# x passed transposed as well, a first block in halves, and nine matmuls on zeros

## What was changed

x is also passed as `x_cols`, of 128 partitions by 32 chunks by 256 tokens, and is loaded in eleven pieces into `xT`. The transposes of x on TensorE are gone, and h_hi and h_lo are made from `xT`. The first weight block comes in two halves issued by ScalarE, and its splits and matmuls go by halves. Nine matmuls on zeros stand at the beginning of TensorE's program. x in rows is still loaded, for the squares: later than before, and its squares and the rotary tables are made later.

```diff
+XT_PIECES = ((0, 1), (1, 2), (2, 4), (4, 6), (6, 8), (8, 12), (12, 16), (16, 20), (20, 24), (24, 28), (28, KC))
+XT_AT = {0: (5,), 2: (6,), 4: (7,), 6: (8,), 8: (9,), 10: (10,)}
+X_AT = range(10, 26, 2)
+SQUARES_AT = range(13, 29, 2)
+SPINS = 9
...
-            sp.dma_start(ident[:], ident_c).then_inc(ident_loaded, 16)
-            load_x(0)
+            load_xT(0)
             sp.dma_start(norm_w[:], norm_cols).then_inc(norm_loaded, 16)
+            load_xT(1)
...
-                    if p.n0 == 0 and b % 2 == 0 and b // 2 + 1 < DM // GRP:
-                        load_x(b // 2 + 1)
-                    if p.n0 == 0 and b == 14:
-                        load_tables()
+                    if p.n0 == 0:
+                        if b in (1, 2, 3):
+                            load_xT(b + 1)
+                        for k in XT_AT.get(b - 4, ()):
+                            load_xT(k)
+                        if b == 5:
+                            sp.dma_start(ident[:], ident_c).then_inc(ident_loaded, 16)
+                        if b in X_AT:
+                            load_x((b - X_AT[0]) // 2)
+                        if b == 17:
+                            load_tables()
...
+            for j in range(2):
+                nc.scalar.dma_start(raw[:, 0, j], w_in_ab[j * P:(j + 1) * P, A_K:A_K + GRP]) \
+                    .then_inc(half_loaded[j], 16)
+            def split_hi_first():
+                for j, done in enumerate((half_w_hi, hi_ready)):
+                    act.wait_ge(xT_loaded[j], 16)
+                    nc.scalar.activation(h_hi[:, j], xT[:, j], ACT.Copy, scale=norm_w[:, 0, j:j + 1]) \
+                        .then_inc((half_h_hi, first_hi)[j], 1)
+                    act.wait_ge(half_loaded[j], 16)
+                    nc.scalar.activation(w_hi[:, 0, j], raw[:, 0, j], ACT.Copy).then_inc(done, 1)
...
-                if 14 <= b < 22:
+                if b in SQUARES_AT:
...
-            pe.wait_ge(ident_loaded, 16)
-            for m in range(FIRST_AHEAD):
-                first_x(m)
+            pe.wait_ge(spin_set, 1)
+            for _ in range(SPINS):
+                nc.tensor.matmul(proj[1][1][:], spin[:, 0:P], spin[:], start=True, stop=True)
+            def first_block():
+                for j in range(2):
+                    tiles = [(proj[0][t][:], slice(t * P, (t + 1) * P)) for t in range(TT)]
+                    pe.wait_ge((half_h_hi, first_hi)[j], 1)
+                    pe.wait_ge((half_w_hi, hi_ready)[j], 1)
+                    for dst, toks in tiles:
+                        nc.tensor.matmul(dst, h_hi[:, j, toks], w_hi[:, 0, j], start=j == 0, stop=False)
+                    pe.wait_ge((half_h_lo, first_split)[j], 1)
+                    for dst, toks in tiles:
+                        nc.tensor.matmul(dst, h_lo[:, j, toks], w_hi[:, 0, j], start=False, stop=False)
+                    pe.wait_ge((half_w_lo, lo_ready)[j], 1)
+                    for dst, toks in tiles:
+                        last = nc.tensor.matmul(dst, h_hi[:, j, toks], w_lo[:, 0, j], start=False, stop=False)
+                last.then_inc(block_done, 1)
...
-                    product(p, b)
-                    if p.n0 == 0 and b + FIRST_AHEAD < KC // 2:
-                        first_x(b + FIRST_AHEAD)
+                    if p.n0 == 0 and b == 0:
+                        first_block()
+                    else:
+                        product(p, b)
```

More of the change, by code:

```diff
@@ L219, in inverses_after, with build @@
     return h + 1 if kind in "AB" else 2 * (h + 1) - 32
-def build(nc, x, w_in_ab, w_out_ab, w_in_c, w_out_c, norm_cols, q_norm, k_norm, final_w, bias_b, sinks,
+def build(nc, x, x_cols, w_in_ab, w_out_ab, w_in_c, w_out_c, norm_cols, q_norm, k_norm, final_w, bias_b, sinks,
           ident_c, cos_c, sin_c, neg_dist_c, slopes_c, out):
@@ L286, in build @@
         warm, _ = place("warm", [P, 1], F32)
-        x_in, _ = place("x_in", [P, TT, DM], F32, at=y_at)
+        xT, _ = place("xT", [P, KC, SEQ], F32, at=y_at)
+        x_in, _ = place("x_in", [P, TT, DM], F32, at=y_at + KC * SEQ * 4)
+        spin, _ = place("spin", [P, GRP], F32R, at=p_at)
         x_fin, _ = place("x_fin", [P, TT, DM], F32, at=h_at)
@@ L302, in build @@
         x_ps = ctx.enter_context(nc.psum_tensor("x_ps", [P, 2, SEQ], F32))
-        first_ps = [x_ps, sc_ps, tr_ps, o_ps]
         def sem(name):
@@ L309, in build @@
         x_loaded = [sem(f"x_loaded{k}") for k in range(DM // GRP)]
+        xT_loaded = [sem(f"xT_loaded{k}") for k in range(len(XT_PIECES))]
+        half_loaded = [sem("half_loaded0"), sem("half_loaded1")]
         ident_loaded = sem("ident_loaded")
@@ L325, in build @@
         drained = [sem("drained0"), sem("drained1")]
-        first_filled = sem("first_filled")
+        spin_set = sem("spin_set")
+        half_w_hi = sem("half_w_hi")
+        half_w_lo = sem("half_w_lo")
+        half_h_hi = sem("half_h_hi")
+        half_h_lo = sem("half_h_lo")
         first_hi = sem("first_hi")
@@ L373, in load_x, with load_xT @@
                 sp.dma_start(x_in[:, :, cols], x_rows[:, :, cols]).then_inc(x_loaded[k], 16)
-            sp.dma_start(ident[:], ident_c).then_inc(ident_loaded, 16)
-            load_x(0)
+            def load_xT(k):
+                first, last_k = XT_PIECES[k]
+                sp.dma_start(xT[:, first:last_k], x_cols[:, first:last_k]).then_inc(xT_loaded[k], 16)
+            load_xT(0)
             sp.dma_start(norm_w[:], norm_cols).then_inc(norm_loaded, 16)
+            load_xT(1)
             def load_tables():
@@ L408, in body @@
                     src = w[c * 2 * P:(c + 1) * 2 * P, bass.ds(col + step * p.i, GRP)]
-                    sp.dma_start(raw[:, b % RING], src.rearrange("(j p) n -> p j n", p=P)) \
-                        .then_inc(raw_loaded[b % RING], 16)
-                    if p.n0 == 0 and b % 2 == 0 and b // 2 + 1 < DM // GRP:
-                        load_x(b // 2 + 1)
-                    if p.n0 == 0 and b == 14:
-                        load_tables()
+                    if not (p.n0 == 0 and b == 0):
+                        sp.dma_start(raw[:, b % RING], src.rearrange("(j p) n -> p j n", p=P)) \
+                            .then_inc(raw_loaded[b % RING], 16)
+                    if p.n0 == 0:
[9 more added lines that the diff above has]
+                            load_tables()
                     if p.side == "B" and b in (2, 7, 12, 17):
@@ L484, in _ @@
         def _(act):
-            def split_hi_first(n):
-                act.wait_ge(raw_loaded[n], 16)
-                nc.scalar.activation(w_hi[:, n], raw[:, n], ACT.Copy).then_inc(hi_ready, 1)
+            for j in range(2):
[8 more added lines that the diff above has]
+                    nc.scalar.activation(w_hi[:, 0, j], raw[:, 0, j], ACT.Copy).then_inc(done, 1)
             def first_x(m):
-                act.wait_ge(first_filled, m + 1)
+                for k, (first, last_k) in enumerate(XT_PIECES):
+                    if first == 2 * m:
+                        act.wait_ge(xT_loaded[k], 16)
                 for j in range(2):
                     k = 2 * m + j
-                    last = nc.scalar.activation(h_hi[:, k], first_ps[m % 4][:, j], ACT.Copy, scale=norm_w[:, 0, k:k + 1])
+                    last = nc.scalar.activation(h_hi[:, k], xT[:, k], ACT.Copy, scale=norm_w[:, 0, k:k + 1])
                 last.then_inc(first_hi, 1)
@@ L503, in split_hi_at @@
                     act.wait_ge(block_done, n - RING + 1)
-                act.wait_ge(raw_loaded[slot], 16 * (p.n * (NB // RING) + (b + AHEAD) // RING + 1))
+                act.wait_ge(raw_loaded[slot], 16 * (p.n * (NB // RING) + (b + AHEAD) // RING + (slot > 0)))
                 nc.scalar.activation(w_hi[:, slot], raw[:, slot], ACT.Copy).then_inc(hi_ready, 1)
@@ L524, in _ @@
             act.wait_ge(norm_loaded, 16)
[L525 to L528, removed]
+            split_hi_first()
+            first_x(1)
+            act.wait_ge(raw_loaded[1], 16)
+            nc.scalar.activation(w_hi[:, 1], raw[:, 1], ACT.Copy).then_inc(hi_ready, 1)
             def body(p):
@@ L628, in first_x, with split_lo_first @@
                     k = 2 * m + j
-                    last = nc.vector.scalar_tensor_tensor(h_lo[:, k], first_ps[m % 4][:, j], norm_w[:, 0, k:k + 1],
+                    last = nc.vector.scalar_tensor_tensor(h_lo[:, k], xT[:, k], norm_w[:, 0, k:k + 1],
                                                           h_hi[:, k].bitcast(F32), ALU.mult, ALU.subtract)
                 last.then_inc(first_split, 1)
+            def split_lo_first():
+                for j in range(2):
+                    dve.wait_ge((half_h_hi, first_hi)[j], 1)
+                    nc.vector.scalar_tensor_tensor(h_lo[:, j], xT[:, j], norm_w[:, 0, j:j + 1],
+                                                   h_hi[:, j].bitcast(F32), ALU.mult, ALU.subtract) \
+                        .then_inc((half_h_lo, first_split)[j], 1)
+                    dve.wait_ge((half_w_hi, hi_ready)[j], 1)
```

(24 more changed lines are left out.)

## The computation

```python
def rms_norm(x, w):
    xf = x.astype(jnp.float32)
    y = xf * lax.rsqrt(jnp.mean(xf * xf, axis=-1, keepdims=True) + NORM_EPS)
    return (y * w.astype(jnp.float32)).astype(x.dtype)
...
for layer in range(DEPTH):
    h = rms_norm(x, norm_w[layer])
    if layer % 2 == 0:
        z = h @ w_in_ab[e]
        qa, ka, va, qb, kb, vb, gate = split_cols(z, [A_Q, A_KV, A_KV, B_W, B_W, B_W, AB_WIDTH])
        ...                                    # global and neighbourhood attention
        x = x + y @ w_out_ab[e]
    else:
        ...                                    # windowed attention
return rms_norm(x, final_norm_w)
```

## Baseline

| what | value |
|---|---|
| time, three executions | 2909.68, 2910.92, 2909.67 us |
| median | 2909.68 us |
| span of the profiled execution | 2908.6 us |
| TensorE matmuls, busy | 2883.2 us (99%) |
| VectorE, busy | 1608.9 us (55%) |
| ScalarE, busy | 1341.6 us (46%) |
| mean DMA rate over the span | 189 GB/s |
| DMA rate, 8 to 20 us | 372 to 407 GB/s |
| VectorE making a low part (128x1024) | 1225 ns |
| ScalarE's copy of a high part (128x1024) | 1059 ns |
| splits of h, two chunks: ScalarE, VectorE | 0.84, 0.88 us |

### Profiler output for the unedited kernel

The page is one execution under the profiler, slowest core; times in us unless marked ns, Lnnn a source line. Parts: engine busy times, 40 slices in busy tenths (PEclk is TensorE's granted clock), DMA queues, the critical chain, the costliest instruction groups (busy, mean ns, idle before and its releaser), DMA issues.

```text
span 2908.6 us, 38523 instructions
## 1 busy us (share of the span) xinstructions
PE 2883.2 (99%) x13368; PEld 2395.5 (82%) x13368; DVE 1608.9 (55%) x1931; ACT 1341.6 (46%) x1737; POOL 15.5 (1%) x13
## 2 busy tenths in 40 slices
PE   8999999999999999999999999999999999999997
PEld 7888888888888888888888888888888888888886
DVE  6655666545545455455555545556554655565554
ACT  5444554544444444444444444545544455543333
POOL 0000000000000000000000000000000000000000
PEclk9999999999999999999999999999999999999999
DMA  7665555556565565556656666555556555575554
GB/s 242 195 190 172 173 174 174 172 188 192 181 200 178 188 198 175 192 198 218 216 203 207 204 193 181 168 178 168 180 180 191 171 172 177 173 258 190 194 195 166
DMA packets 285523, 550.20 MB, mean 189 GB/s; under 512 B 17360, under 2 KB 22352, under 8 KB 285392
## 3 DMA queue, kind: packets, MB, share of 16 engines
q1 hardware_dynamic: 285392, 548.47, 59.0%
HBM read 540.02 MB, written 8.39 MB: 189 GB/s over the span
## 4 chain that ended last, share of the span: by engine, by line
PE 55%; issue 44%; DVE 1%; ACT 0%; DMA 0%; SPq 0%; POOLq 0%; POOL 0%; ACTq 0%; DVEq 0%
PE proj L926 17%; PE proj L928 17%; PE proj L927 17%; PE x_ps L968 1%; PE tr_ps L992 0%; PE o_ps L928 0%; PE sc_ps L928 0%; PE o_ps L927 0%; PE o_ps L926 0%; PE sc_ps L927 0%; PE sc_ps L926 0%; DVE w_lo L620 0%; PE o_ps L1002 0%; DMA raw<-in_w_in_ab 0%; ACT x_fin L609 0%
## 5 line engine op out<-in xcount | busy, mean ns | idle before, releaser
L620 DVE TENSOR_TENSOR w_lo<-raw,w_hi 128x1024 fp32r<-128x1024 f32 x990 | 1212.5, 1225 | 1111.2 <-ACT w_hi L505 1105.7
L505 ACT ACTIVATE w_hi<-raw 128x1024 fp32r<-128x1024 f32 x990 | 1048.1, 1059 | 926.0 <-PE proj L928 804.8
L926 PE MATMUL proj<-w_hi,h_hi 128*128 128x512 f32 x2944 | 1165.7, 396 | 4.6 <-DVE w_lo L645 4.1
L928 PE MATMUL proj<-w_hi,h_lo 128*128 128x512 f32 x2944 | 1149.6, 390 | 0.0
L927 PE MATMUL proj<-w_lo,h_hi 128*128 128x512 f32 x2944 | 1147.7, 390 | 0.0
L928 PEld LDWEIGHTS proj<-w_hi,h_lo 128*128 128x128 f32 x2944 | 553.1, 188 | 118.9
L926 PEld LDWEIGHTS proj<-w_hi,h_hi 128*128 128x128 f32 x2944 | 553.8, 188 | 113.4 <-DVE w_lo L645 4.5
L927 PEld LDWEIGHTS proj<-w_lo,h_hi 128*128 128x128 f32 x2944 | 554.4, 188 | 108.3
L926 PE MATMUL proj<-w_hi,y_hi 128*128 128x512 f32 x1024 | 401.5, 392 | 0.0
L928 PE MATMUL proj<-w_hi,y_lo 128*128 128x512 f32 x1024 | 398.9, 390 | 0.0
L927 PE MATMUL proj<-w_lo,y_hi 128*128 128x512 f32 x1024 | 398.6, 389 | 0.0
(11 more groups left out here) (119 smaller groups left out, 1101.8 us busy)
## 6 DMA issues: line engine op xcount, KB each, us to landing
raw<-in_w_in_ab SPq DMA_DIRECT2D x416, 512.0 KB, 3.5
raw<-in_w_in_c SPq DMA_DIRECT2D x320, 512.0 KB, 3.7
raw<-in_w_out_ab SPq DMA_DIRECT2D x128, 512.0 KB, 3.4
raw<-in_w_out_c SPq DMA_DIRECT2D x128, 512.0 KB, 3.6
x_in<-in_x SPq DMA_DIRECT2D x8, 512.0 KB, 5.9
bias<-in_bias_b SPq DMA_DIRECT2D x16, 256.0 KB, 3.6
x_fin<-x_residual SPq DMA_DIRECT2D x4, 1024.0 KB, 8.3
out<-x_fin SPq DMA_DIRECT2D x6, 512.0 KB, 4.9
```

What stands on the lines that cost most here:

```text
L505: nc.scalar.activation(w_hi[:, slot], raw[:, slot], ACT.Copy).then_inc(hi_ready, 1)
L620: nc.vector.tensor_tensor(w_lo[:, slot], raw[:, slot], w_hi[:, slot].bitcast(F32), ALU.subtract) \
L926: nc.tensor.matmul(dst, hi, r_hi, start=start, stop=False)
L928: return nc.tensor.matmul(dst, lo, r_hi, start=False, stop=stop)
```

## On the chip

New time over old: 0.9971, so close to no change.

The changed kernel takes 2901.88 us (median of eight executions, 2900.20 to 2903.43), the kernel before 2910.36 us in the same series (2909.67 to 2910.92). The ratio is 0.9971, 95% interval 0.9963 to 0.998: 8.5 us less, where 12.9 less was forecast. The profiled execution took 2900.93 us.

What follows compares the result with a forecast made beforehand. TensorE, busy for 99% of the span, was taken as the bound. Block 14 starting at 45.8 instead of 58.7 us saves 12.9: 2909.7 - 12.9 = 2896.8 us, range 2893.5 to 2900.0.

Steps and rivals of the forecast that it cites:

- The pace: Blocks 1 to 13 of the first product: 2.72 us each without transposes, 35.4 us in all, where a block took 3.20.
- The side work: Beside blocks 1 to 13: copies (1.9 us), subtractions (2.1) and transfers (2.0) fit in 2.72; VectorE has room for squares and tables.
- The start of block 1: Block 1 on TensorE: starts at about 10.4 us instead of 16.90; range 7.3 to 11.5, the latter with the clock late.
- The 8.1: Ahead of block 1: its weights, a whole 512 KB transfer behind some 0.8 MB, land near 8.1 us by estimate.
- The 2.36: From weights landing to product, 2.36 us: read before the change at the first block, behind ScalarE's copy and VectorE's subtraction.
- The clock: TensorE at the start: zeros and block 0 were expected to have raised the clock by block 1.
- a late rise: If the clock rises only after the gap ahead of block 1, some ten matmuls pay 0.2 us each, 2 us.
- The sum: Block 14 starts at 45.8 instead of near 58.7 us, 12.9 us earlier, all of it taken off the kernel's time.
- the lower end: Low end of the predicted range, 2893.5 us: block 1 starting at 7.3 at the earliest.

## Review

### Why the forecast had the right cause and too large a gain

What the change brought is mainly TensorE's time for the transposes. With fourteen groups of four transposes put back, read by nobody, the kernel took 2908.5 us against 2901.9: 6.6 of the measured 8.5 us (6.4 by the ratios to the kernel before in each series). The rest, some 2 us, is by the trace an earlier start less what the clock took back: block 1 starts 5.1 us sooner (one of the fourteen groups of transposes is in that), and its product takes 4.4 us where a block takes 2.7. By the times alone this rest isn't clear of the noise: with the transposes put back the ratio to the kernel before is 0.9993 (0.9983 to 1.0002). The gain is 4.4 us short of the forecast: TensorE started the product of block 1 later than was said (1.4 us), it ran eight matmuls there at the lower clock (1.6 us), and some 1.4 us are not explained.

- **The pace, right.** Said: blocks 1 to 13 go from about 3.2 to 2.72 us. The trace shows 2.72 from block 2 on, and 13 x 0.49 = 6.4 us.
- **The side work, right.** Said: the splits, the transfers and the later squares and tables fit. TensorE shows no long wait behind block 1's start, though the DMA engines are busy without a break to about 60 us (a busy share of 0.99 to 1.07 in every window from 6 us on).
- **The start of block 1, mis-sized by 1.4 us.** Said: its weights land near 8.1, and 2.36 us later, at 10.4, it starts. It started at 11.84. The 8.1 was an estimate without a working; the data land at 8.2 to 8.9 us in the profiled executions (8.67 in the changed kernel), and with the weights split first they were seen to land at 8.54 and 8.23, about as late as the piece of xT. This is 0.6 of the 1.4 us. The other 0.8 us is the way from landing to matmul: 8.67 to 11.84 is 3.17 us, not 2.36. (TensorE's idle time ahead of block 1 is 3.17 us too, by coincidence: it begins where block 0 ends, also at 8.67.) The 2.36 was read where only the weights were still to be split, since x had been split before. Now both arrive at about the same time and both go through ScalarE (0.91 + 0.96) and then VectorE (1.24). Doing the weights first left it at 3.25 (8.54 to 11.79), since VectorE's 0.88 for xT then comes last. Holding back the transfers behind them left the landing at 8.65.
- **The clock, wrong.** Said: the zeros and block 0 will have raised it by block 1; a late rise would cost 2 us, which went into the range and not into the sum. They did raise it, but it fell again: TensorE idled for 3.17 us, and from 12.42 on eight matmuls took 0.40 to 0.43 us in place of 0.23, 1.6 us. That the gap is the cause of this fall is shown: with 13 matmuls on zeros in it the slow ones are gone and block 2 starts 1.9 us earlier, 1.6 of it from the clock; the median is 2899.9. Without the zeros at the beginning the kernel took 2900.5, no longer than with them, since block 0 at the lower clock still ended (11.0) before block 1's data were split (12.0). In the profiled execution the nine zeros finished block 0 early and so made the gap that lost their clock.
- **The sum.** 12.9 - 1.4 - 1.6 = 9.9; the profiled execution's span fell by 9.4, and 0.5 of the difference lies behind the first pair, where the same work took 2801.1 us instead of 2800.6 (from ScalarE's first drain of that pair, at 98.13 and at 107.98 us, to the end), unexplained. The measured median is another 1.0 us longer than the profiled execution. Seven of the eight executions had the lower mean clock, at a median of 2902.1 against 2900.2 for the eighth. The two kernels with zeros in the gap had no such execution. But the profiled execution is itself one of the seven and has the fall in it. How the clock moved in the others, three of them near 2903.4, isn't traced, so the cause of this last microsecond stays open. The forecast's time of 2896.8 started from 2909.7 for the kernel before, which took 2910.4 in the measured series, 0.7 more.
- **Its arithmetic.** 16.90 + 13 x 3.21 is 58.6 and not 58.7, so the steps give 12.8 and not 12.9; a start at 7.3 gives 2893.7 as the lower end, not 2893.5. Neither matters beside the 3.0 us above.

On the clock the Trainium skill, "TensorE: Matmul & The Clock Gate", section "Part 1: The HAM clock gate", says that the half rate is the array's resting state, which lasting work lifts and idleness brings back, and that the point of the switch differs between runs of one kernel. The traces agree: eight slow matmuls after 3.17 us of idleness in the changed kernel, eight after 3.06 with the weights split first, and none in the profiled executions with 2.53 (later transfers held back), 1.95 (transposes put back) and 0.98 us (no zeros). The forecast counted the rise and not the return.

The load of block 0 in halves was not tried alone. That block 0 could end at 11.0 without harm shows that its early end, at 8.7, was worth nothing as long as block 1's data came when they did.

### What to carry to other kernels

Price work removed from a saturated engine by its cadence there: that part of the forecast, 6.4 us, came out at 6.2 to 6.6. For the start, find the first block whose data come through the common queue, and count every split behind its landing, not the delay read where half of them were already done. Before adding matmuls on zeros, look at what follows them: here an early first block was followed by a wait of 3.17 us and the clock was lost again, while a slow first block that reached to within 1 us of the next (2900.5 us), or zeros in the wait itself (2899.9), did at least as well as the change (2901.9).

### What was not expected of the hardware

- The record of the granted clock and the pace disagree at the start. Before the change, the windows from 12 to 16 us show:

```profile
12.00:14.00 2.00, 2.00 (x6) 1.58 (x5) 1.61 (x2) 1.28 (x2) 0.00 (x0) 1.00 1.03 384
14.00:16.00 2.00, 2.00 (x6) 1.54 (x5) 0.84 (x1) 0.00 (x0) 0.00 (x0) 1.00 1.04 384
```

  A clock of 1.00, yet six matmuls in 2 us, 0.43 us apart; in the changed kernel the same six per window stand at 0.59 and 0.55. In these traces the spacing of the matmuls tells the level at the start, and the record shows only the fall after a rise.
- The same nine zeros raised the clock at different points: by 5.7 us in the changed kernel's trace, but only between 6.6 and 7.4 us where the transposes were put back and where the later transfers were held back; there block 0's first two matmuls still took about 0.49 us each.
- The piece of xT for block 1, 256 KB, is the long member of the changed kernel's chain of work that ended last (start us, us, what):

```profile
2.57 0.04 issue
2.61 6.04 DMA xT<-in_x_cols
8.67 0.91 ACT h_hi L532 x2
9.58 0.96 ACT w_hi L566
10.56 1.24 DVE w_lo L694
```

  It took 6.04 us, with ten transfers issued in the first 4.2 us. In the windows from 2 to 8 us the DMA engines moved 300, 278 and 386 GB/s at a busy share of 0.96 to 1.03. The Trainium skill, "DMA: Bandwidth & Descriptors", section "Queues, rings and completion order", says that the queues of SyncE and ScalarE are rings on the same sixteen engines; the busy share near 1.0 with both in use agrees.
